# A two-layer decoder step on eight cores: tokens, states and results passed to and from HBM with channels as the leading axis

## What was changed

The host hands over `X` with channels leading (`xT`, 1024 rows of 2192 tokens) and both states padded and with channels leading (`sconvT`, `spoolT`); the kernel loads each tile straight into `X`, the convolution states into `VE` and the pooling states into `HB`, the last two by GpSimd's converting queue. The first tile comes as four loads of two channel chunks, the others as one load each, all issued at the start. Results are stored as they lie in SBUF, and the host turns them. The transposes, their copies, the staging buffers and the float32 identity are gone; the order of the remaining work stays, except that the store of a final tile now follows its norm at once.

```diff
-    xp = dt_in("xp", [2048, D])
-    xs = dt_in("xs", [128, D])
+    xT = dt_in("xT", [D, NT])
     sconv = dt_in("sconv", [16, 30, D])
     spool = dt_in("spool", [16, 15, D])
-    meta = dt_in("meta", [16, D])
+    sconvT = dt_in("sconvT", [D, 608])
+    spoolT = dt_in("spoolT", [D, 368])
...
-    yp = dt_out("yp", [2048, D])
-    ys = dt_out("ys", [128, D])
-    ncp = dt_out("ncp", [30, D])
-    ncs = dt_out("ncs", [16, 30, D])
-    npp = dt_out("npp", [15, D])
-    nps = dt_out("nps", [16, 15, D])
+    yT = dt_out("yT", [D, NT])
+    ncv = dt_out("ncv", [128, 8, 158])
+    npv = dt_out("npv", [128, 8, 143])
+    nco = dt_out("nco", [16, 22, D])
+    npo = dt_out("npo", [16, 7, D])
...
+        xTv = xT.rearrange("(c p) n -> p c n", p=128)
+        yTv = yT.rearrange("(c p) n -> p c n", p=128)
+        for q in range(4):
+            sc.dma("sp", [(X[:, 2 * q:2 * q + 2, 0:512], xTv[:, 2 * q:2 * q + 2, 0:512])], d_x[q],
+                   writes=[rX(2 * q, 0, 512), rX(2 * q + 1, 0, 512)])
+        sc.dma("sp", [(VEC[:], vecs)], d_const, writes=["vec"])
+        for ti in range(1, 5):
+            c0, n = TILES[ti]
+            sc.dma("sp", [(X[:, :, c0:c0 + n], xTv[:, :, c0:c0 + n])], d_x[3 + ti],
+                   writes=[rX(c, c0, n) for c in range(8)])
...
+        sc.dma("pool", [(VE[:, :, VS0:VS0 + 608], sconvT.rearrange("(c p) n -> p c n", p=128))], d_st,
+               writes=[rVE(c, VS0, 608) for c in range(8)])
+        sc.dma("sp", [(nco[:, :, :], sconv[:, 8:30, :])], d_pt, writes=["nco"], is_output=True)
+        sc.dma("sp", [(npo[:, :, :], spool[:, 8:15, :])], d_pt, writes=["npo"], is_output=True)
...
-        def load_rows(src_ap, nrows, dst_fn, dst_ranges_fn):
-            sap, srng, sd = STG[in_ctr[0] % 4]
-            in_ctr[0] += 1
-            sc.dma("sp", [(sap[0:nrows, :], src_ap)], sd, writes=[srng])
-            for half in range(2):
-                b = nb()
-
-                def tr(e, half=half, b=b, sap=sap):
-                    ins = None
-                    for cc in range(4):
-                        c = half * 4 + cc
-                        ins = e.transpose(out=ps[:, b, cc * nrows:(cc + 1) * nrows],
-                                          in_=sap[0:nrows, c * 128:(c + 1) * 128],
-                                          identity=ident[0:nrows, 0:nrows])
-                    return ins
-                sc.op("pe", tr, reads=[srng, "ident"], writes=[rPS(b)])
-                src = ps[:, b, 0:4 * nrows].rearrange("p (c n) -> p c n", c=4)
-                copy_op(alt_eng(), dst_fn(half), src, [rPS(b)], dst_ranges_fn(half))
-
-        def load_x_cols(col0, ncols, src_ap):
-            load_rows(src_ap, ncols,
-                      lambda half: X[:, half * 4:(half + 1) * 4, col0:col0 + ncols],
-                      lambda half: [rX(half * 4 + cc, col0, ncols) for cc in range(4)])
...
-        def load_states():
-            for q in range(4):
-                def dstf(half, q=q):
-                    return VE[:, half * 4:(half + 1) * 4, VS0 + q * 4 * 38:VS0 + (q + 1) * 4 * 38] \
-                        .rearrange("p c (s j) -> p c s j", j=38)[:, :, :, 0:30]
-                s_ = in_ctr[0] % 2
-                in_ctr[0] += 1
-                sc.dma("sp", [(IN[0:120, s_, :], sconv[q * 4:(q + 1) * 4].rearrange("s j d -> (s j) d"))], d_in[s_],
-                       writes=[rIN(s_)])
-                for half in range(2):
-                    b = nb()
-
-                    def tr(e, half=half, b=b, s_=s_):
-                        ins = None
-                        for cc in range(4):
-                            c = half * 4 + cc
-                            ins = e.transpose(out=ps[:, b, cc * 120:(cc + 1) * 120], in_=IN[0:120, s_, c * 128:(c + 1) * 128],
-                                              identity=ident[0:120, 0:120])
-                        return ins
-                    sc.op("pe", tr, reads=[rIN(s_), "ident"], writes=[rPS(b)])
-                    src = ps[:, b, 0:480].rearrange("p (c s j) -> p c s j", c=4, s=4)
-                    copy_op(alt_eng(), dstf(half), src, [rPS(b)],
-                            [rVE(half * 4 + cc, VS0 + q * 152, 152) for cc in range(4)])
...
-        load_tile(0)
         for step in range(8):
-            if step + 1 < 5:
-                load_tile(step + 1)
             if step < 5:
                 rmsnorm_to_H(0, *TILES[step])
-            if step == 2:
-                load_states()
...
-        def out_rows(src_fn, nrows, stg_slot_ap, stg_rng, dma_pairs_fn, dsem, name, src_reads):
-            for half in range(2):
-                b = nb()
-
-                def tr(e, half=half, b=b):
-                    ins = None
-                    for cc in range(4):
-                        c = half * 4 + cc
-                        ins = e.transpose(out=ps[0:nrows, b, cc * 128:(cc + 1) * 128], in_=src_fn(c), identity=ident[:])
-                    return ins
-                sc.op("pe", tr, reads=list(src_reads) + ["ident"], writes=[rPS(b)])
-                copy_op(alt_eng(), stg_slot_ap[0:nrows, half * 512:(half + 1) * 512], ps[0:nrows, b, :], [rPS(b)], [stg_rng])
-            sc.dma("sp", dma_pairs_fn(), dsem, reads=[stg_rng], writes=[name], is_output=True)
...
         def nc_out():
-            out_rows(lambda c: VO[:, c, 0:30], 30, IN[:, 0, :], rIN(0), lambda: [(ncp[:, :], IN[0:30, 0, :])], d_in[0], "ncp",
-                     [rSTall])
-            out_rows(lambda c: VO[:, c, 30:158], 128, IN[:, 1, :], rIN(1),
-                     lambda: [(ncs[s_, 22:30, :], IN[s_ * 8:(s_ + 1) * 8, 1, :]) for s_ in range(16)], d_in[1], "ncs_new",
-                     [rSTall])
+            sc.dma("sp", [(ncv[:, :, :], VO[:, :, :])], d_misc, reads=[rSTall], writes=["ncv"], is_output=True)
...
-                for q in range(2):
-                    s_ = in_ctr[0] % 2
-                    in_ctr[0] += 1
-                    sc.dma("sp", [(IN[0:120, s_, :], spool[q * 8:(q + 1) * 8].rearrange("s j d -> (s j) d"))], d_in[s_],
-                           writes=[rIN(s_)])
-                    for half in range(2):
-                        b = nb()
-
-                        def tr(e, half=half, b=b, s_=s_):
-                            ins = None
-                            for cc in range(4):
-                                c = half * 4 + cc
-                                ins = e.transpose(out=ps[:, b, cc * 120:(cc + 1) * 120],
-                                                  in_=IN[0:120, s_, c * 128:(c + 1) * 128], identity=ident[0:120, 0:120])
-                            return ins
-                        sc.op("pe", tr, reads=[rIN(s_), "ident"], writes=[rPS(b)])
-                        src = ps[:, b, 0:480].rearrange("p (c s j) -> p c s j", c=4, s=8)
-                        dst = HB[:, hb_, half * 4:(half + 1) * 4, 31 + q * 184:31 + (q + 1) * 184] \
-                            .rearrange("p c (s j) -> p c s j", j=23)[:, :, :, 0:15]
-                        copy_op(alt_eng(), dst, src, [rPS(b)], [rHB(hb_, half * 4 + cc, 31 + q * 184, 184) for cc in range(4)])
+                sc.dma("pool", [(HB[:, hb_, :, 31:399], spoolT.rearrange("(c p) n -> p c n", p=128))], d_sp,
+                       writes=[rHB(hb_, c, 30, 370) for c in range(8)])
...
         def np_out():
-            out_rows(lambda c: VO[:, c, 15:30], 15, IN[:, 0, :], rIN(0), lambda: [(npp[:, :], IN[0:15, 0, :])],
-                     d_in[0], "npp", [("ST", 0, 6144)])
-            out_rows(lambda c: VO[:, c, 30:158], 128, IN[:, 1, :], rIN(1),
-                     lambda: [(nps[s_, 7:15, :], IN[s_ * 8:(s_ + 1) * 8, 1, :]) for s_ in range(16)], d_in[1], "nps_new",
-                     [("ST", 0, 6144)])
+            sc.dma("sp", [(npv[:, :, :], VO[:, :, 15:158])], d_misc, reads=[("ST", 0, 6144)], writes=["npv"], is_output=True)
...
-        def final_Tr(fi):
+        def final_out(fi):
             c0, n = FTL[fi]
             yb = fi % 2
-            blocks = []
-            if fi < NF - 1:
-                for blk in range(n // 128):
-                    cc = c0 + blk * 128
-                    if cc == 0:
-                        blocks.append((0, 128, 16, yp[0:112, :]))
-                    else:
-                        blocks.append((blk * 128, 128, 0, yp[cc - 16:cc + 112, :]))
-            else:
-                blocks.append((0, 16, 0, yp[2032:2048, :]))
-                blocks.append((16, 128, 0, ys[:, :]))
-            for (o, nc_, skip, dst) in blocks:
-                sap, srng, sd = STG[ost_ctr[0] % 4]
-                ost_ctr[0] += 1
-                out_rows(lambda c, yb=yb, o=o, nc_=nc_: YT[:, yb, c, o:o + nc_], nc_, sap, srng,
-                         lambda dst=dst, sap=sap, skip=skip, nc_=nc_: [(dst, sap[skip:nc_, :])], sd, ("y", fi, o),
-                         [rYT(yb, c, 0, 512) for c in range(8)])
+            sc.dma("sp", [(yTv[:, :, c0:c0 + n], YT[:, yb, :, 0:n])], d_y[yb], reads=[rYT(yb, c, 0, n) for c in range(8)],
```

(139 more changed lines are left out.)

## The program it belongs to

```python
def trunk(x, ...):
    for i in range(DEPTH):                       # DEPTH = 2, D_MODEL = 1024
        h = rmsnorm(x, norm_mix_g[i])
        if i % 2 == 0: out, st = conv_module(h, conv_prev, ...)
        else:          out, st = pool_mixer(h, pool_prev, ...)
        x = x + out
        h = rmsnorm(x, norm_mlp_g[i])
        x = x + square(relu(h @ mlp_w1[i])) @ mlp_w2[i]      # D_FF = 4096
    return rmsnorm(x, final_g), new_conv, new_pool

def conv_module(h, prev, ...):
    a, gate = split(h @ w_pw1 + b_pw1)           # 1024 -> 2 x 1024
    ext = concat([prev, a * sigmoid(gate)])      # prev: 30 rows of state
    z = silu(layernorm(depthwise_conv31(ext) + b_dw))
    return z @ w_pw2 + b_pw2, ext[:, -30:]

def pool_mixer(h, prev, ...):
    ext = concat([prev, h])                      # prev: 15 rows of state
    p = trailing_mean(ext, windows 2, 4, 8, 16, one per 256 channels) - h
    return (p @ w_grp + b_grp) * scale, ext[:, -15:]
```

## The kernel as it stood

| | |
|---|---|
| time, median of 3 runs | 1716.79 us (1715.78 to 1718.36) |
| span of the profiled execution | 1714.4 us (cores 1709.4 to 1714.4) |
| TensorE (PE) busy | 1598.4 us, 93% |
| VectorE (DVE) busy | 703.3 us, 41% |
| ScalarE (ACT) busy | 556.0 us, 32% |
| GpSimd (POOL) busy | 384.7 us, 22% |
| DMA | 66.16 MB in 43267 packets |
| chain that ended last | PE 84%, DVE 6%, ACT 5%, issue 2%, DMA 2% |

### One profiled run, no edit

The page is one execution under the profiler, slowest core; times in us unless marked ns, Lnnn a source line. Parts: engine busy times, 40 slices in busy tenths (PEclk is TensorE's granted clock), DMA queues, the critical chain, the costliest instruction groups (busy, mean ns, idle before and its releaser), DMA issues.

```text
span 1714.4 us, 25442 instructions; the slowest of 8 cores (1709.4 to 1714.4 us)
## 1 busy us (share of the span) xinstructions
PE 1598.4 (93%) x8656; PEld 790.3 (46%) x8656; DVE 703.3 (41%) x1391; ACT 556.0 (32%) x1176; POOL 384.7 (22%) x627
## 2 busy tenths in 40 slices
PE   5899999999967899999999995989999999999986
PEld 4445444445533444444444442334444444444454
DVE  3434456666436324133132145595132232231365
ACT  3443466667445320310301302134301202203233
POOL 1002254544200220311301304441302303203100
PEclk8899999999988899999999997697999999999997
DMA  9705100000024030512223103002113203204022
GB/s 228 151 1 66 18 9 1 1 1 1 2 25 73 2 49 0 74 25 26 49 25 50 27 12 50 1 1 39 25 25 50 40 11 54 46 1 75 1 97 112
DMA packets 43267, 66.16 MB, mean 39 GB/s; under 512 B 1736, under 2 KB 29512, under 8 KB 43093
## 3 DMA queue, kind: packets, MB, share of 16 engines
q0 software_dynamic: 36560, 40.38, 17.0%
q1 hardware_dynamic: 6581, 24.16, 4.7%
HBM read 94.75 MB, written 12.05 MB: 62 GB/s over the span
## 4 chain that ended last, share of the span: by engine, by line
PE 84%; DVE 6%; ACT 5%; issue 2%; DMA 2%; POOL 1%; DVEq 0%; ACTq 0%; SPq 0%; POOLq 0%
PE ps L821 28%; PE ps L850 27%; PE ps L674 9%; PE ps L1020 4%; PE ps L485 4%; PE ps L493 3%; PE ps L753 3%; PE ps L439 2%; DVE Hreg L449 2%; DMA IN<-xp 2%; ACT SQR L437 2%; DVE Hreg L736 1%; DVE Hreg L733 1%; PE ps L420 1%; PE ps L1022 1%
## 5 line engine op out<-in xcount | busy, mean ns | idle before, releaser
L821 PE MATMUL ps<-Hreg,Wreg 128*128 128x512 bf16 (+1 forms) x2560 | 482.5, 351 | 1.0 <-DVE Hreg L449 1.0
L850 PE MATMUL ps<-Sreg,Wreg 128*128 128x512 bf16 (+2 forms) x2624 | 477.8, 345 | 0.0
L826 ACT ACTIVATE SQR<-ps 128x512 bf16<-128x512 f32 (+1 forms) x320 | 165.5, 536 | 665.1 <-PE ps L821 663.3
L850 PEld LDWEIGHTS ps<-Sreg,Wreg 128*128 128x128 bf16 x2624 | 240.4, 98 | 235.5
L821 PEld LDWEIGHTS ps<-Hreg,Wreg 128*128 128x128 bf16 x2560 | 234.1, 98 | 247.5 <-issue 9.9
L854 DVE TENSOR_TENSOR X<-ps,X 128x512 f32<-128x512 f32 (+2 forms) x328 | 191.0, 601 | 264.1 <-PE ps L850 264.1
L828 DVE TENSOR_TENSOR Sreg<-SQR 128x512 bf16<-128x512 bf16 (+1 forms) x160 | 82.7, 517 | 385.2 <-ACT SQR L826 385.2
L828 POOL TENSOR_TENSOR Sreg<-SQR 128x512 bf16<-128x512 bf16 (+1 forms) x160 | 150.6, 941 | 351.8 <-ACT SQR L826 351.8
L674 PE MATMUL ps<-Sreg,Hreg 128*128 128x512 bf16 x620 | 136.9, 379 | 1.7 <-ACT SQR L701 1.7
L140 POOL DMA_DIRECT2D Wreg<-w_m x32 | 27.1, 847 | 485.2 <-PE ps L850 346.0
L449 DVE SCALAR_TENSOR_TENSOR Hreg<-X,G,ST 128x512 bf16<-128x512 f32 (+4 forms) x168 | 98.3, 658 | 73.9 <-ACT ST L445 73.9
(11 more groups left out here) (134 smaller groups left out, 1102.2 us busy)
## 6 DMA issues: line engine op xcount, KB each, us to landing
Wreg<-w_m POOLq DMA_DIRECT2D x32, 1024.0 KB, 12.3
ZB<-xp SPq DMA_DIRECT2D x8, 512.0 KB, 9.6
Wreg<-w_pw POOLq DMA_DIRECT2D x8, 512.0 KB, 27.3
yp<-ZB SPq DMA_DIRECT2D x8, 512.0 KB, 2.9
IN<-xp SPq DMA_DIRECT2D x7, 512.0 KB, 10.3
yp<-IN SPq DMA_DIRECT2D x7, 512.0 KB, 2.7
Wreg<-w_pw POOLq DMA_DIRECT2D x2, 1024.0 KB, 11.5
IN<-sconv SPq DMA_DIRECT2D x4, 480.0 KB, 5.6
```

Of the source, the lines that this page charges most:

```text
L821: ins = e.matmul(ps[:, b, 0:n], lhsT=WA[s][:, k, j * 128:(j + 1) * 128], rhs=H[:, k, c0:c0 + n], start=(k == 0), stop=(k == 7))
L826: sc.op("act", lambda e, b=b, n=n, i=i: e.activation(out=SQR[:, i, 0:n], in_=ps[:, b, 0:n], func=AF.Relu), reads=[rPS(b)], writes=[rSQ(i)])
L850: ins = e.matmul(ps[:, b, 0:n], lhsT=WB[sl][:, k % 4, m * 128:(m + 1) * 128], rhs=HID[:, k, c0:c0 + n], start=(k == 0), stop=(k == 7))
```

## Timing with the edit

The kernel now needs 3.8% less time.

| | before | after |
|---|---|---|
| time, median | 1716.79 us (1715.78 to 1718.36) | 1652.51 us (1651.10 to 1654.28, 4 runs) |
| ratio | | 0.9624, 95% interval 0.9611 to 0.9636 |
| profiled execution: time | 1715.78 us | 1651.58 us |
| profiled execution: span | 1714.4 us (cores 1709.4 to 1714.4) | 1650.0 us (cores 1642.8 to 1650.0) |
| PE / DVE / ACT busy | 1598.4 / 703.3 / 556.0 us | 1528.4 / 678.2 / 529.8 us |

Some executions, of most kernels here, had one or both dies at a lower granted clock and took 2.9 to 15% longer; they are left out of all comparisons, and three medians that stand in the later expectations (1686.3, 1680.8 and 1670.6 us) still hold one or two of them.

The account below looks back on a forecast made before the run. The prediction took TensorE as idle only in the first 94 us and last 70 us; gains of 28 (head), 33 (tail) and 4 us (middle) sum to 65 us, giving 1654 us, between 1638 and 1674 us.

Parts of the forecast that it names:

- Head: Kernel start, first 94 us: without transposes and copies the matmul stream is unbroken from 65 us, not 93.69; gain 28 us.
- The steps: At the start: first projection group near 36 us, then 21 us of projections and 8 us of statistics, unbroken at 65 us.
- the sum: Whole kernel: 28 us at the start, 33 us at the end and 4 us between, together 65 us gained.
- The claim that the loads would not get faster: At the start: the DMA engines are already full, at 1.13 with 243 GB/s, so loads gain nothing.
- That the first tiles gain by no longer waiting for staging buffers: At the start: the first two tiles no longer wait for staging buffers; no separate size given.
- only the two ends leave TensorE idle: Whole kernel: TensorE idles only in the first 94 us and the last 70 us, and the change acts on both.
- Tail: From the last down projection: TensorE ends near 1668 us, the kernel near 1681 us before the other gains; gain 33 us.
- Middle: Between the two ends: removing state transposes from a TensorE-bound stage frees about 4 us.
- the reservation: Middle: the pool-state load must wait for its half of the double buffer, taking back part of about 4 us.
- The way to end slower: Short-row loads delay first tile and weights over 40 us, pool-state load stalls VectorE 25 us: about 1722 us; slower 0.03.
- The two prices of that forecast: Over 40 us for the delayed first tile and weights at the start, 25 us for VectorE's stall on pool states.

## Looking back

### Why the prediction was right

The main cause. The old kernel put transposes and their copies into the program order of TensorE, ScalarE and VectorE at its two ends, where nothing else could fill the time; taking them out, with the waits that came with them, gave 64 us (1716.8 to 1652.5). At the end of the kernel, putting the results' transposes, copies and row stores back alone cost 32.0 us (1684.5 us). At its start, adding the tokens' transposes and copies as work that nothing reads, with the tokens still loaded straight into place, cost 17.7 us (1670.2 us), and loading them as rows through staging buffers 16.5 us (1669.0 us): for the tokens it is the work in the order, not the loads. The rest of the head, 28.0 - 17 = 11 us, fits the 10.3 us in which the old trace has the convolution states' transposes and the waits between them (61.70 to 71.98 us). About 5 us of these look like waits for state rows to land in two staging buffers, so there the loads have a part. That share was not isolated, because the state rows, put back alone in the changed kernel, queued behind the tokens (1675.0 us).

Head, forecast 28 us, measured 28.0 us. The steps held too: the first projections were forecast near 36 us and came at 33.95 us. The matmul stream was to be unbroken by 65 us, after three blocks (32 projection products of one tile with one slot of weights each), and the fourth block began at 65.50 us. Part of the precision is luck: the first block began 2 us early, and its products took 2.8 us longer than the forecast's 1.73 us for eight, because the first sixteen ran at about half the later rate (3.57 and 3.04 us for eight, later 1.89 us). What paces this head is named nowhere in the sum: the first block began 0.25 us after its weights landed (33.70 us), 3.2 us after the statistics ahead of it, and the third 0.25 us after its own (54.62 us). The claim that the loads would not get faster held: the first three tiles had landed at 13.7, 25.7 and 37.3 us, against 13.9, 26.3 and 38.9 us before. That the first tiles gain by no longer waiting for staging buffers did not hold as a cause: direct loads with the old work in the order start the first block at 44.03 us, staged ones at 43.97 us.

The forecast began by saying that only the two ends leave TensorE idle. That overlooks two single waits in the middle of the old trace, 16.4 us ahead of the convolution's second projections and 19.1 us ahead of the pooling products. Both are still there (16.4 and 17.7 us), so the sum did not suffer.

Tail, forecast 33 us, measured 33.3 us. From the start of the last down projection, TensorE with its statistics was to need 68 us and the rest 13 us; its last product ended after 67.1 us (1635.8 us), and the end came 14.2 us later. The forecast named both transposes and copies as the cost. With the transposes alone put back the kernel took 1667.9 and 1671.1 us, 15.4 and 18.6 us more, so they are about half; the copies and what stands behind them are the rest. The row stores, which were left out together with the copies, are not: no copy of the old tail waited for a store, and the old kernel ended 3.6 us after its last copy, the changed one ends 4.5 us after its last norm. 1.6 us of the rest is clock: the last tile's 64 products took 5.80 us for 4.16 us now, and the granted clock was 0.72 of full speed between 1680 and 1700 us, that is, at the lower of its two levels (1.2 GHz) for part of the time, after sums that had come one at a time behind the squares. Around the same products now it is 1.00. The Trainium skill, "TensorE: Matmul & The Clock Gate", "Part 4: PE-mode transpose", says that the output of such a transpose lands in PSUM, so that a copy has to follow. The trace agrees: 36 copies, 598 ns each on ScalarE and 685 to 691 ns on VectorE, follow the transposes of the old tail from 1642 us on, 23 us of both engines' time. Eight sums take 4.01 us where the squares stand behind copies, and 1.89 us with the transposes put back alone.

Middle, forecast 4 us for the state transposes with the reservation that the load of the pooling states, now waiting for its buffer, may take part of it back; measured 3.1 us net, and this is the term whose mechanism was half wrong. The stretch from the first convolution product to the first MLP gained 2.5 us (350.9 to 348.4 us). The pooling stage gained nothing: 99.1 us before, 98.9 us after. The reservation was right and too weak, since the late load of the pooling states took back all of what that stage gave: it could only start at 1106.1 us, VectorE waited 4.97 us for it, and TensorE 9.04 us for VectorE. Another place for these states, loaded earlier, was not tried. The remaining differences, 2.1 us gained from the first MLP to the pooling stage and 1.6 us lost from there to the last stage (the pooling stage's 0.2 us included), are differences between single executions of two cores, and no run explains them. So that the net comes near the forecast is luck.

The way to end slower. Loads of short rows, all at once beside the weights, were to delay the first tile and the weights by over 40 us. The first tile was not delayed (13.7 us, 13.9 us before). The weights were: those of the first block landed at 33.70 us instead of 29.5 us, those of the third at 54.62 us instead of 51.1 us, and TensorE waited 3.2 us and 0.42 us for them. That the early token loads are the reason is not shown: with the tokens staged as rows again, the two landed at 33.8 and 62.5 us. VectorE was to stall for 25 us on the pooling states, and stalled for 4.97 us. (The two prices of that forecast, added to its 1654 us, give 1719 us and not its 1722 us.)

The sum was 28 + 33 + 4 = 65 us; the profiled executions differ by 28.0 + 33.3 + 3.1 = 64.4 us, the medians by 64.3 us.

### What to carry to other kernels

Work on an in-order engine is worth its full time, and more, only where that engine has nothing else to do: read the two ends of the trace, and for each inserted group look at what stands behind it on every engine that it uses, since about half of the tail's cost here was not the transposes but their copies and the squares and adds behind them. When such work is put back alone to size it, check first what else its loads now queue behind: two of six runs here measured a queue beside what they were meant for. And when a load moves to a buffer that is freed late, its landing joins the chain even if the engine work that it replaces is gone. Check the releaser that a trace names, too: the wait before the first projections was put down to VectorE, and it was a load of weights that had landed 0.25 us earlier.

### What the runs showed of the hardware

Three numbers were larger than expected. A 1.4 MB and a 0.45 MB copy from HBM to HBM, issued ahead of the token loads on the same queue, held the first 64 KB of tokens so long that their transposes began at 17.58 us; without the copies ahead they began at 4.41 us. State rows that were asked for at 27.0 us, behind 9 MB of tokens, took 30.2 us to land, and TensorE waited 12.2 us for them. And the copies did not hold up their own queue alone. The Trainium skill, "DMA: Bandwidth & Descriptors", "Issuing engines are not separate DMA queues", says that transfers of all issuing engines share the same 16 DMA engines and interleave. The trace agrees: with the two copies issued ahead on SyncE's queue, the first two loads of weights, on GpSimd's queue, landed at 30.1 and 40.9 us, and without them at 22.1 and 33.8 us.

Rows of 2 KB (512 tokens of one channel) show no cost here against rows of 4 KB (one token), with weights in flight beside them in both kernels: the DMA engines moved 259 and 255 GB/s in the two stretches from 20 to 40 us, with a busy share of 1.11 in both, against 243 GB/s at 1.13 before, and the third tile had landed at 37.3 us, against 38.9 us.
